# A two-block transformer layer in one kernel: x comes in turned as well, and the first norm reads it from memory instead of transposing it on TensorE

## The chip, the cores and the metric

The kernel runs on one core of a Trainium2 chip. The metric is the device time of one execution in microseconds (us), lower is better. The median of three runs of the kernel before is 2863.72 us (2861.49 to 2864.27).

## The reference

The input x has 256 tokens of 2048 features, everything in float32. Two transformer blocks follow each other. Only the first norm and the projection behind it matter here; the rest is named in a word.

```python
def rms_norm(x, g):
    y = xf * lax.rsqrt(jnp.mean(xf * xf, axis=-1, keepdims=True) + NORM_EPS)
    return (y * g.astype(jnp.float32)).astype(x.dtype)

h = rms_norm(x, mix_pre_g[l])
proj = h @ w_in[l]                                  # 2048 x 7168
q_da, k_da, v_da, f_hg, q_hg, i_hg, g_hg = jnp.split(proj, IN_SPLITS, axis=-1)
...                                                 # differential attention, hgrn2, w_out, x = x + norm
m = rms_norm(mem, mem_norm_g[l])                    # 256 rows of memory, for the cross attention
...                                                 # cross attention, ffn, then the second block
```

The weights are about 510 MB in all, read once.

## The kernel before

**Precision.** Each float32 weight tile is split into a high part (RH, a rounded copy made by ScalarE) and a low part (RL = RAW - RH, made by VectorE, for a few slots by GpSimd), and the activations likewise (AH and AL, side by side in A_HL). A product is made of high x (high and low) and low x high.

**Slots.** The weights are cut into slots of 512 KB in the order of use; the table `slots` sets the order of everything. Slots 0 to 7 are q0 (two passes of four slots, each slot four blocks of 128 features by 256 columns), 8 to 15 are k0, 16 to 23 are v0, then q1, k1, v1 and so on. For each slot SyncE issues a load into one of three RAW buffers, once the low part of the slot three before it is made; ScalarE makes RH (four buffers, free once the slot four before is multiplied), VectorE makes RL, TensorE multiplies. In `by_feature` (q, k) an even slot runs its 8 high matmuls of 512 columns first and then its 8 low ones of 256, an odd slot the low ones first, so that two slots' high matmuls stand together. In `by_token` (v) all parts alternate.

**The ring.** So a slot's load waits for the slot three before: load, high part, low part, next load. ScalarE and VectorE run three slots ahead of TensorE (`LA = 3`).

**Side tasks.** Other work is cut into tasks that `yield` the slot number behind which each piece stands on its engine (`sides.behind(i)`). `SETUP = first("k0")` is 8. `row_task(0)` squares x and makes 1/rms of each token, turned over tokens by two transposes, and copied to RR; the evictions of q0 multiply by RR. `setup_task` loads tables and makes the attention bias (a 12 KB store and a 1 MB load back by GpSimd's queue). `mem_task` norms the memory rows.

**The first norm.** `norm(0)` on TensorE turns x over, 32 transposes of 128x128 into PSUM, as the four column parts of x land; ScalarE makes AH = x * gain and VectorE AL from PSUM. The scale 1/rms is applied later, when results leave PSUM. In the order of issue x (8 loads of 256 KB) stands ahead of the first weights:

```python
for c in range(4):
    cs = slice(512 * c, 512 * c + 512)
    for b in range(2):
        g.dma_start(X[:, b, cs], xv[:, b, cs]).then_inc(s_x[c], 16)
for i, (src, per, w) in enumerate(slots):
```

**PSUM.** q0's two passes fill banks 0, 1 and 2, 3. Pass 0 of k0 goes to banks 4, 5; its pass 1 (slot 12 on) takes banks 0, 1 and waits for the eviction of q0's pass 0; v0 (slot 16 on) waits for that of pass 1. In the kernel before both evictions stand on VectorE behind slot 7 (after the low part of slot 10).

Of the kernel before, what the change touches and what calls it, by code (L numbers as in the profile page):

```python
# [7 lines left out]
F32 = mybir.dt.float32  # L8
# [5 lines left out]
P = 128  # L14
# [62 lines left out]
def build(nc, A, out, scratch):  # L77
    ctx = ExitStack()
    with ctx:
# [140 lines left out]
        on_pool = {i for n in ("q0", "cq", "co0", "co1", "Fg0", "K0", "Hg0") for i in groups[n][1:2]}  # L220
# [4 lines left out]
        s_x = [sem(f"x_loaded_{c}") for c in range(4)]  # L225
# [166 lines left out]
        MEM = U(4, 2).rearrange("p (b d) -> p b d", b=2)  # L392
        ODA = U(3).rearrange("p (b h d) -> p b h d", b=2, h=8)
# [70 lines left out]
        def tensor(g):  # L464
# [13 lines left out]
            def wait_unit(name, p=0):  # L478
                if name in norm_of:
                    if p == 0:  # L480
                        g.wait_ge(s_nlo, 8 * norm_of[name] + 2)
                elif (name, p) in before:
                    for s, v in free_of[before[name, p]]:
                        g.wait_ge(s, v)
# [7 lines left out]
            def by_feature(name, HL, ready=None):  # L492


                for p, ids in enumerate(passes[name]):
                    banks, k = unit[name, p], 0
                    wait_unit(name, p)
                    for i in ids:
                        hi, lo = parts(i)

                        for high in ((True, False), (False, True))[(i - ids[0]) % 2]:
# [14 lines left out]
                            if high == (i - ids[0]) % 2:  # L516
# [64 lines left out]
            def norm(n):  # L581
                banks = NORM_BANKS[n]

                def turn_over(i, blk):
# [4 lines left out]
                    if n == 0:  # L589
                        g.wait_ge(s_x[i // 2], 32)  # L590
                    elif i // 2 < 3:
# [9 lines left out]
                if n:  # L601
                    for i in range(8):
                        turn_over(i, 0)
                for i in range(8):
                    if not n:
                        turn_over(i, 0)
                    turn_over(i, 1)
# [4 lines left out]
            def row_task(n):  # L612
                yield first(NORMED[n]) + 6
# [253 lines left out]
            norm(0)  # L867
# [64 lines left out]
        def scalar(g):  # L932
# [46 lines left out]
            def norm(n, H, next_slot):  # L979
                gain = ("mix_pre_g", "cross_pre_g", "ffn_pre_g", "norm_mix_pre_2", "norm_ffn_pre_2")[n]  # L980
                free = (None, "wo3", "cq", "Fu10", "yb3")[n]
                if not n:
                    g.wait_ge(s_gains, 16)
                else:
                    g.wait_ge(s_slot, last(free) + 1)
                for i in range(8):
                    if i == 2:
                        upto(next_slot + 1)
                    g.wait_ge(s_tr, 8 * n + i + 1)
                    for c in range(2):  # L990
                        t = act(H[:, 2 * i + c, :], PS[:, NORM_BANKS[n][i], c * T:c * T + T], scale=gcol(gain, 2 * i + c))
                    t.then_inc(s_nhi, 1)

# [8 lines left out]
            def row_task(n):  # L1002
                at = first(NORMED[n])
                ss = stat(f"row_ssq{n}", 4).rearrange("p (b h) -> p b h", b=2)
                for q, (half, b) in enumerate(X_HALF):
                    yield at + q
                    if 4 * n + q:
                        g.wait_ge(s_rsq, 4 * n + q)
                    act(SP4, X[:, b, 1024 * half:1024 * half + 1024], ACT.Square,
                        accum=ss[:, b, half:half + 1]).then_inc(s_rsq, 1)  # L1010
                yield at + 5
# [24 lines left out]
            def mem_task():  # L1036
                ss, r = stat("mem_ssq", 2), stat("mem_scale", 2)
                for b in range(2):
                    yield SETUP + 4 + 2 * b
                    g.wait_ge(s_memld, 64)  # L1040
                    act(U(6 + b), MEM[:, b, :], ACT.Square, accum=ss[:, b:b + 1]).then_inc(s_mem_a, 1)
                for b in range(2):
                    yield SETUP + 9 + 2 * b
# [211 lines left out]

            g.dma_start(EYE[:, :], A["c_eye"]).then_inc(s_eye, 16)
            g.dma_start(GC[:, :], A["gains"]).then_inc(s_gains, 16)
            norm(0, AH, 0)
# [116 lines left out]
        def vector(g):  # L1375
# [31 lines left out]
            def through(name, evict=None):  # L1407
                for p, ids in enumerate(passes[name]):
                    for i in ids:
# [3 lines left out]
                        if name in NORMED and i == last(name):  # L1413
# [21 lines left out]
            def norm(n, H, L, next_slot):  # L1435
                gain = ("mix_pre_g", "cross_pre_g", "ffn_pre_g", "norm_mix_pre_2", "norm_ffn_pre_2")[n]
                for i in range(8):
# [6 lines left out]
                    t.then_inc(s_nlo, 1)  # L1444

# [18 lines left out]
            def row_task(n):  # L1464
                ss, total = stat(f"row_ssq{n}", 4).rearrange("p (b h) -> p b h", b=2), stat(f"row_sum{n}", 2)
                yield first(NORMED[n]) + 4
                g.wait_ge(s_rsq, 4 * n + 4)
                step(red(total, ss, ALU.add))
                mean(stat(f"row_mean{n}", 2), total, D).then_inc(s_rsum, 1)

# [27 lines left out]
            def mem_task():  # L1498
                yield SETUP + 7
# [255 lines left out]
            def gla_inputs(j):  # L1755
                return [(s_z_v, 11 + 3 * j), (s_free_v, read_v[f"Q{j}"])]

            sides = Sides(row_task(0), setup_task(), mem_task(), *[head_task(h) for h in range(8)], f_task(0), f_task(1),
                          head_norm_task(0), head_norm_task(1),
# [102 lines left out]
            norm(0, AH, AL, 0)  # L1862
            for j in range(2):
                through(f"q{j}", rowed(U(0)[:, 1024 * j:1024 * j + 1024], 0, 0.125))
# [84 lines left out]
        def gpsimd(g):  # L1949
# [36 lines left out]
            def row_task(n):  # L1986
                yield first(NORMED[n]) + 4.5
# [12 lines left out]
            def mem_task():  # L2000
                yield SETUP + 7
# [81 lines left out]
            upto(1)  # L2083
# [109 lines left out]
```

## Time and profile before

| | us |
|---|---|
| median of three runs | 2863.72 |
| the profiled execution, its own time | 2862.28 |
| its span, first to last instruction | 2860.4 |
| TensorE busy | 2820.0 (99%) |
| VectorE busy | 1761.5 (62%) |
| ScalarE busy | 1400.5 (49%) |
| GpSimd busy | 99.0 (3%) |
| TensorE busy in the first 200 us | 188.0 |

The profile is of one execution. The span leaves out 1.88 us around the instructions. Times in the rows are us from the first instruction; "idle before" in square brackets is the time an engine did nothing before the row, and behind the arrow what ended it. Matmul rows give the time to the modelled end of the last one; what one costs in a stream is the distance of starts: from 25.08 to 28.73 us 16 matmuls of 512 columns, 0.228 us each.

### The profile page before, as it was taken

How to read it: one execution, taken by the hardware profiler on the slowest of the kernel's cores; microseconds unless marked ns; L12 is line 12 of the kernel's file. 1: busy time of each engine (PE TensorE's matmuls, PEld its weight loads, DVE VectorE, ACT ScalarE, POOL GpSimd, SP SyncE). 2: the span in 40 equal slices, each digit the busy share in tenths (PEclk: the TensorE clock that was granted, in tenths of full speed). 3: DMA queues.
4: the chain of work that ended last, by engine and by line, in shares of the span. 5: the costliest groups of instructions: out<-in, count | busy, mean ns of one | idle time of the engine just before them, and what ended most of it. 6: DMA issues, size and time to landing. Idle time of an engine off the chain costs nothing.

```text
span 2860.4 us, 37283 instructions
## 1 busy us (share of the span) xinstructions
PE 2820.0 (99%) x15236; PEld 2434.3 (85%) x15236; DVE 1761.5 (62%) x1973; ACT 1400.5 (49%) x1707; POOL 99.0 (3%) x72
## 2 busy tenths in 40 slices
PE   8999999999999999999999999999999999999998
PEld 7888888788888888887888887888878888888886
DVE  5678875666645565566668755666566555655555
ACT  5655454664444443445545545454454444444443
POOL 0000000110000000002001000000010000000001
PEclk9999999999999999999999999999999999999999
DMA  7555456456666666655554565665555666556654
GB/s 248 164 161 169 133 177 194 154 184 182 188 203 189 186 195 191 191 175 172 175 157 148 174 187 154 192 198 191 193 183 178 200 195 192 179 188 204 189 183 162
DMA packets 432090, 520.56 MB, mean 182 GB/s; under 512 B 18032, under 2 KB 346144, under 8 KB 431280
## 3 DMA queue, kind: packets, MB, share of 16 engines
q1 hardware_dynamic: 430304, 510.52, 57.6%
q0 software_dynamic: 1328, 7.42, 0.8%
q8 instruction: 120, 1.97, 0.3%
q14 instruction: 50, 0.41, 0.0%
q10 hardware_dynamic: 288, 0.24, 0.0%
HBM read 516.01 MB, written 2.11 MB: 181 GB/s over the span
## 4 chain that ended last, share of the span: by engine, by line
PE 92%; DVE 3%; DMA 2%; issue 1%; ACT 1%; POOL 0%; SPq 0%; DVEq 0%; ACTq 0%; POOLq 0%
PE PS L467 91%; DMA RAW<-in_w_in 2%; DVE RL L1380 1%; DVE X L1386 1%; DMA RAW<-in_w_ffn_out 1%; PE PS L470 1%; ACT RH L937 1%; DVE AR L1380 0%; POOL ST L1984 0%; ACT SP L937 0%; DVE A_HL L1386 0%; POOL RL L1961 0%; SPq L2118 0%; ACT AR L937 0%; ACT B_HL L937 0%
## 5 line engine op out<-in xcount | busy, mean ns | idle before, releaser
L1380 DVE TENSOR_TENSOR RL<-RAW,RH 128x1024 fp32r<-128x1024 f32 x954 | 1162.7, 1231 | 879.1 <-ACT RH L937 875.8
L937 ACT ACTIVATE RH<-RAW 128x1024 fp32r<-128x1024 f32 (+1 forms) x961 | 1004.4, 1057 | 961.9 <-PE PS L467 556.3
L467 PE MATMUL PS<-A_HL,RH 128*128 128x512 f32 (+1 forms) x3280 | 792.5, 392 | 2.5 <-issue 1.5
L467 PEld LDWEIGHTS PS<-A_HL,RH 128*128 128x128 f32 (+1 forms) x3280 | 601.0, 188 | 122.6 <-issue 3.0
L467 PE MATMUL PS<-RH,A_HL 128*128 128x512 f32 x1728 | 538.7, 390 | 1.6 <-DVE RL L1380 1.6
L467 PE MATMUL PS<-B_HL,RH 128*128 128x512 f32 x1856 | 444.3, 391 | 0.5 <-DVE B_HL L1386 0.5
L467 PE MATMUL PS<-A_HL,RL 128*128 128x256 f32 (+1 forms) x3280 | 437.4, 284 | 1.6 <-POOL RL L1961 0.8
L467 PEld LDWEIGHTS PS<-A_HL,RL 128*128 128x128 f32 (+1 forms) x3280 | 421.2, 190 | 19.5 <-DVE RL L1380 1.6
L467 PEld LDWEIGHTS PS<-B_HL,RH 128*128 128x128 f32 x1856 | 340.9, 188 | 66.6 <-DVE B_HL L1386 0.7
L467 PEld LDWEIGHTS PS<-RH,A_HL 128*128 128x128 f32 x1728 | 324.4, 188 | 69.8 <-DVE RL L1380 2.4
L467 PE MATMUL PS<-RL,A_HL 128*128 128x512 f32 x864 | 336.2, 389 | 0.0
L467 PE MATMUL PS<-RH,B_HL 128*128 128x512 f32 x832 | 258.4, 390 | 0.6 <-DVE RL L1380 0.6
L467 PEld LDWEIGHTS PS<-B_HL,RL 128*128 128x128 f32 x1856 | 238.1, 191 | 8.9
L1380 DVE TENSOR_TENSOR AR<-PS,AR 128x512 f32<-128x512 f32 (+2 forms) x230 | 158.8, 695 | 137.4 <-ACT AR L937 122.4
L467 PE MATMUL PS<-B_HL,RL 128*128 128x256 f32 x1856 | 242.1, 283 | 0.0
L937 ACT ACTIVATE AR<-PS 128x512 f32<-128x512 f32 (+1 forms) x186 | 113.8, 614 | 225.8 <-PE PS L467 223.7
L467 PEld LDWEIGHTS PS<-RL,A_HL 128*128 128x128 f32 x864 | 162.3, 188 | 33.4 <-issue 0.2
L467 PEld LDWEIGHTS PS<-RH,B_HL 128*128 128x128 f32 x832 | 156.2, 188 | 34.0 <-DVE RL L1380 1.6
L467 PE MATMUL PS<-RL,B_HL 128*128 128x512 f32 x416 | 161.9, 389 | 0.0
L1380 DVE TENSOR_TENSOR AR<-AR 128x512 f32<-128x512 f32 (+3 forms) x181 | 131.9, 763 | 3.2
L937 ACT ACTIVATE AR<-AR 128x1024 f32<-128x1024 f32 (+2 forms) x82 | 84.2, 1035 | 54.7 <-DVE AR L1380 51.6
L467 PE MATMUL PS<-AR 128*128 128x64 f32 (+6 forms) x722 | 96.2, 292 | 2.4 <-ACT AR L937 1.1
(105 smaller groups left out, 992.2 us busy)
## 6 DMA issues: line engine op xcount, KB each, us to landing
RAW<-in_w_in SPq DMA_DIRECT2D x288, 512.0 KB, 3.8
RAW<-in_w_ffn_in SPq DMA_DIRECT2D x176, 512.0 KB, 4.5
RAW<-in_w_ffn_out SPq DMA_DIRECT2D x88, 512.0 KB, 4.7
RAW<-in_w_ffn_gate SPq DMA_DIRECT2D x88, 512.0 KB, 4.4
RAW<-in_w_ffn_up SPq DMA_DIRECT2D x88, 512.0 KB, 4.5
RAW<-in_w_ffn_down SPq DMA_DIRECT2D x88, 512.0 KB, 4.7
RAW<-in_w_out SPq DMA_DIRECT2D x64, 512.0 KB, 4.4
RAW<-in_w_branch_b SPq DMA_DIRECT2D x32, 512.0 KB, 4.4
```

Of the source, the lines that this page charges most:

```text
L467: return g.matmul(o, l, r, start=start, stop=stop, skip_group_check=True)
L470: return g.transpose(o, i, ident)
L937: return g.activation(o, i, f, bias=bias, scale=scale, accum_out=accum)
L1380: return g.tensor_tensor(o, a, b, f)
L1386: return g.scalar_tensor_tensor(o, a, s, b, f0, f1)
```

## The change

The host also passes x turned (`x_turned`, 128 partitions by 16 blocks by 256 tokens). Four loads of 512 KB bring it into XT, which shares its room with the memory rows loaded later; each stands ahead of one of the first four slots of weights. `first_norm` on ScalarE and VectorE reads XT in place of PSUM and takes up the slots' high and low parts in between; TensorE has no transposes left there. x itself (for the squares and the residual) comes in as four loads of 512 KB behind slots 4 to 7. Slots 1 and 3 run their high matmuls first. Slot 1's low part goes from GpSimd to VectorE. ScalarE runs one tiny activation ahead, for the table. The row scale's pieces stand 2 to 2.5 slots later, q0's evictions at 8.5 and 9.5 (`q0_task`), the memory rows' loads behind slots 12, 14, 16 and 18 instead of 11 to 14, and their norm later. The gains are loaded ahead of the identity.

```diff
-        on_pool = {i for n in ("q0", "cq", "co0", "co1", "Fg0", "K0", "Hg0") for i in groups[n][1:2]}
+        on_pool = {i for n in ("cq", "co0", "co1", "Fg0", "K0", "Hg0") for i in groups[n][1:2]}
+        XT = U(4, 2).rearrange("p (k t) -> p k t", t=T)
...
-                        for high in ((True, False), (False, True))[(i - ids[0]) % 2]:
+                        turned = (i - ids[0]) % 2 == 1 and i > 3
+                        for high in (not turned, turned):
...
             def row_task(n):
-                yield first(NORMED[n]) + 6
+                yield first(NORMED[n]) + (6, 8.5)[n == 0]
...
-            norm(0)
             by_feature("q0", A_HL, normed(0))
...
+            def first_norm():
+                g.wait_ge(s_gains, 16)
+                for i in range(8):
+                    g.wait_ge(s_xt[i // 2], 16)
+                    for c in range(2):
+                        t = act(AH[:, 2 * i + c, :], XT[:, 2 * i + c, :], scale=gcol("mix_pre_g", 2 * i + c))
+                    t.then_inc(s_nhi, 1)
+                    if i % 2 and i < 7:
+                        upto(i // 2)
...
+            g.wait_ge(s_init, 1)
+            act(stat("table", 1), NEG[:, 0:1]).then_inc(s_table, 1)
+            first_norm()
...
+            def first_norm():
+                for i in range(8):
+                    g.wait_ge(s_nhi, i + 1)
+                    for c in range(2):
+                        t = stt(AL[:, 2 * i + c, :], XT[:, 2 * i + c, :], gcol("mix_pre_g", 2 * i + c),
+                                AH[:, 2 * i + c, :].bitcast(F32), ALU.mult, ALU.subtract)
+                    t.then_inc(s_nlo, 1)
+                    if i % 2 and i < 7:
+                        upto(i // 2)
...
+            def q0_task():
+                for p in range(2):
+                    yield SETUP + 0.5 + p
+                    rowed(U(0)[:, 0:1024], 0, 0.125)(unit["q0", p], p, low_sum["q0", p])
...
             for i, (src, per, w) in enumerate(slots):
+                if i < 4:
+                    ks = slice(4 * i, 4 * i + 4)
+                    g.dma_start(XT[:, ks, :], xt[:, ks, :]).then_inc(s_xt[i], 16)
...
+                if 4 <= i < 8:
+                    half, b = X_HALF[i - 4]
+                    hs = slice(1024 * half, 1024 * half + 1024)
+                    g.dma_start(X[:, b, hs], xv[:, b, hs]).then_inc(s_x, 16)
                 if i == 10:
+                    g.wait_ge(s_nlo, 8)
...
-                if 11 <= i < 15:
+                if i in (12, 14, 16, 18):
```

On SyncE's queue, which issues the loads of x (X), turned x (in_x_turned), weights (RAW) and memory rows (in_mem), this stood at the start before:

```order
L2118 DMA X<-in_x 128x512 x8
L2125 DMA RAW<-in_w_in 128x4x256 x11
L2127 DMA AR<-in_c_hot 32x384
L2128 DMA AR<-in_c_dead 8x384
L2129 DMA AR<-in_rel_bias 32x8
L2130 DMA AR<-in_lambdas 128x256
L2131 DMA AR<-in_c_mask 128x1024
```

and now, up to the same place:

```order
L2141 DMA AR<-in_x_turned 128x1024
L2147 DMA RAW<-in_w_in 128x4x256
...
L2141 DMA AR<-in_x_turned 128x1024
L2147 DMA RAW<-in_w_in 128x4x256 x2
L2151 DMA X<-in_x 128x1024
L2147 DMA RAW<-in_w_in 128x4x256
...
L2151 DMA X<-in_x 128x1024
L2147 DMA RAW<-in_w_in 128x4x256 x3
L2154 DMA AR<-in_c_hot 32x384
```

Pieces of turned x alternate with slots 0 to 3, pieces of x with slots 5 to 8; the bytes ahead of the small tables are 2 MB more than before.

On ScalarE the start was this (A_HL the norm's high part, RH the slots' high parts, SP the squares of x):

```order
L937 ACT_TABLE_LOAD
L937 ACTIVATE A_HL<-PS,GC 128x256 x4
L937 ACTIVATE RH<-RAW 128x1024 x2
L937 ACTIVATE A_HL<-PS,GC 128x256 x12
L937 ACTIVATE RH<-RAW 128x1024 x2
L937 ACTIVATE SP,ST<-X 128x1024
```

and is now:

```order
L933 ACT_TABLE_LOAD
L933 ACTIVATE ST<-NEG 128x1
L933 ACTIVATE A_HL<-AR,GC 128x256 x4
L933 ACTIVATE RH<-RAW 128x1024
L933 ACTIVATE A_HL<-AR,GC 128x256 x4
L933 ACTIVATE RH<-RAW 128x1024
...
L933 ACTIVATE A_HL<-AR,GC 128x256 x4
L933 ACTIVATE RH<-RAW 128x1024 x3
L933 ACTIVATE SP,ST<-X 128x1024
```

Four pieces of the norm stand ahead of each of the first four slots' high parts, and the first square of x stands behind the high part of slot 5, where it stood behind that of slot 3.

On VectorE q0's two evictions (AR<-PS,AR and AR<-AR,RR) stood together behind the low part (RL) of slot 10:

```order
L1380 TENSOR_TENSOR RL<-RAW,RH 128x1024 x3
L1380 TENSOR_TENSOR AR<-PS,AR 128x512
L1386 SCALAR_TENSOR_TENSOR AR<-AR,RR 128x512
L1380 TENSOR_TENSOR AR<-PS,AR 128x512
L1386 SCALAR_TENSOR_TENSOR AR<-AR,RR 128x512
L1380 TENSOR_TENSOR RL<-RAW,RH 128x1024 x3
```

Now the first stands behind the low part of slot 12 and the second behind that of slot 13:

```order
L1388 TENSOR_TENSOR RL<-RAW,RH 128x1024 x3
L1388 TENSOR_TENSOR AR<-PS,AR 128x512
L1394 SCALAR_TENSOR_TENSOR AR<-AR,RR 128x512
L1388 TENSOR_TENSOR RL<-RAW,RH 128x1024
L1388 TENSOR_TENSOR AR<-PS,AR 128x512
L1394 SCALAR_TENSOR_TENSOR AR<-AR,RR 128x512
```

So the bank that slot 12 takes on TensorE is freed by two instructions that stand behind slot 12's own low part.

## Rows read from the trace of the kernel before

**Rows 1.** Waits of TensorE from 130 us on: total us, times, longest us

```profile
PE PS L470 <- DVE X L1386: 11.6, 13, 1.9
...
PE PS L467 <- DVE RL L1380: 0.6, 2, 0.3
```

**Rows 2.** Chain of waits, first 130 us: start us, us, what

```profile
23.68 5.27 DMA RAW<-in_w_in
...
38.30 9.45 DMA RAW<-in_w_in
...
62.34 7.85 DMA RAW<-in_w_in
...
72.59 25.84 PE PS L467 x116
```

**Rows 3.** Timeline of TensorE, 6 to 35 us: start us, us, engine, line, what

```profile
6.64 1.94 PE L470 MATMUL PS<-EYE,X 128*128 128x128 f32 x8 [6.64 <-DMA X<-in_x]
...
8.50 2.84 PEld L470 LDWEIGHTS PS<-EYE,X 128*128 128x128 f32 x16 [0.32 <-DMA X<-in_x]
...
11.89 1.09 PE L470 MATMUL PS<-EYE,X 128*128 128x128 f32 x8 [0.31 <-DMA X<-in_x]
14.52 2.08 PE L467 MATMUL PS<-A_HL,RH 128*128 128x512 f32 x8 [1.54 <-issue]
...
25.08 3.82 PE L467 MATMUL PS<-A_HL,RH 128*128 128x512 f32 x16
28.73 2.08 PE L467 MATMUL PS<-A_HL,RL 128*128 128x256 f32 x16
30.64 3.82 PE L467 MATMUL PS<-A_HL,RH 128*128 128x512 f32 x16
```

**Rows 4.** Timeline of TensorE at its next two waits (slots 13 and 19)

```profile
52.33 1.11 PE L467 MATMUL PS<-A_HL,RL 128*128 128x256 f32 x8
54.20 1.21 PE L467 MATMUL PS<-A_HL,RL 128*128 128x256 f32 x8 [0.76 <-DVE RL L1380]
...
70.61 0.39 PE L467 MATMUL PS<-RH,A_HL 128*128 128x512 f32 x1
72.59 0.50 PE L467 MATMUL PS<-RH,A_HL 128*128 128x512 f32 x1 [1.60 <-DVE RL L1380]
```

**Rows 5.** Timeline of ScalarE (ACT) and VectorE (DVE), 7 to 43 us

```profile
7.81 1.28 ACT L937 ACT_TABLE_LOAD   x1 [7.81 <-PE PS L470]
9.11 1.57 ACT L937 ACTIVATE A_HL<-PS,GC 128x256 fp32r<-128x256 f32 x4
13.36 1.06 ACT L937 ACTIVATE RH<-RAW 128x1024 fp32r<-128x1024 f32 x1 [2.69 <-DMA RAW<-in_w_in]
14.77 1.06 ACT L937 ACTIVATE RH<-RAW 128x1024 fp32r<-128x1024 f32 x1 [0.35 <-DMA RAW<-in_w_in]
...
9.98 1.66 DVE L1386 SCALAR_TENSOR_TENSOR A_HL<-PS,GC,A_HL 128x256 fp32r<-128x256 f32 x4 [9.98 <-ACT A_HL L937]
14.45 1.23 DVE L1380 TENSOR_TENSOR RL<-RAW,RH 128x1024 fp32r<-128x1024 f32 x1 [2.81 <-ACT RH L937]
...
41.49 0.69 DVE L1386 SCALAR_TENSOR_TENSOR AR<-AR,RR 128x512 f32<-128x512 f32 x1
```

**Rows 6.** Loads issued at 36.45 and at 40.88 us: count, size, us to landing

```profile
RAW<-in_w_in SPq DMA_DIRECT2D x1, 512.0 KB, 8.5
...
RAW<-in_w_in SPq DMA_DIRECT2D x1, 512.0 KB, 10.9
```

**Rows 7.** Windows: us, each engine's busy time (x instructions), granted clock, DMA share, GB/s

```profile
5.00:10.00 5.00, 3.36 (x15) 3.07 (x16) 0.02 (x1) 2.17 (x4) 0.00 (x0) 1.00 0.97 305
...
40.00:50.00 10.00, 10.00 (x58) 8.28 (x58) 5.80 (x7) 2.48 (x3) 0.00 (x0) 1.00 1.03 369
...
1335.00:1340.00 5.00, 3.98 (x17) 3.58 (x18) 4.79 (x8) 4.12 (x10) 2.73 (x2) 0.50 0.01 2
```

**Rows 8.** Timeline of TensorE in the last of these windows

```profile
1335.65 1.97 PE L470 MATMUL PS<-EYE,X 128*128 128x128 f32 x8 [1.61 <-DVE X L1386]
```

## What the change should do, said before it ran

> **What bounds the kernel now.** I read the page's busy times first: TensorE works 2820.0 of 2860.4 us, so only work or idle time of TensorE that goes away shortens the kernel. The list of its waits from 130 us on names no load: the largest entry is the residual additions between stages, 11.6 us in 13 waits, and the slots' low parts cost 0.6 us in 2 [rows 1]. The change touches none of that. Then I read the chain of waits over the first 130 us. Until 72.59 us it runs through loads of weights and the conversions behind them, one load for every three slots, and from 72.59 on it is TensorE's own [rows 2]. So the question is when TensorE is through with slot 18 and goes on with slot 19, now at 72.59 us. All behind that moves as one piece.
>
> TensorE's timeline shows how it gets there. It multiplies its first weights at 14.52 us, after transposes that begin at 6.64 [rows 3]. It waits for the low part of slot 13 until 54.20 and for that of slot 19 until 72.59 us [rows 4]. Sixteen high matmuls take 25.08 to 28.73, 0.228 us each; sixteen low ones 28.73 to 30.64, 0.119 each; so a slot is 5.56 / 2 = 2.78 us [rows 3]. The first row of sixteen is the high parts of slots 3 and 4, so slot 4 begins at 25.08 + 8 x 0.228 = 26.9 us. The two waits: eight low matmuls from 52.33 are issued by 53.29 and the next begins at 54.20, 0.9 us; the matmul behind that of 70.61 is due at 70.84 and comes at 72.59, 1.75 us [rows 4]. From 26.9 to 72.59 are 45.7 us, thus 43.05 of work and 2.65 of waits. Slot 12's low matmuls begin at 52.33, its high ones 1.8 earlier, at 50.5: 23.6 us behind slot 4, eight slots and 1.36 us of small things between them.
>
> **The start, term by term.** Before, x lands in four parts of 512 KB: the first ends the wait at 6.64, the second at 8.50, the last at 11.89 us [rows 3]; slots 0 and 1 land at 13.36 and 14.77 [rows 5]. The third I put between its neighbours, 10.2. The changed queue holds pieces of the same size in another order, so I give them these landings in turn: turned x part 0 at 6.6, slot 0 at 8.5, part 1 at 10.2, slot 1 at 11.9, part 2 at 13.4, slot 2 at 14.8, and part 3 at 16.2, one step of 1.42 us further, which is 512 KB at the 369 GB/s of a full queue [rows 7].
>
> ScalarE: four pieces of the norm took 1.57 us from PSUM. From SBUF no row shows them; 1.06 us, what as many columns cost in one high part, and 1.57 bound them, and I take 1.5, near the row that also has four instructions. A high part takes 1.06 [rows 5]. So the norm's first part ends at 8.1, the high part of slot 0 at 8.5 + 1.1 = 9.6; the further parts of the norm end at 11.7, 14.9 and 17.7, the high parts of slots 1 to 3 at 13.0, 16.0 and 18.8. VectorE adds 1.23 us for a low part: 10.8, 14.2, 17.2 and 20.0; its 1.66 us of the norm [rows 5] fit into each gap.
>
> TensorE begins at 9.6 us in place of 14.52. Now the clock. The first eight transposes take 1.94 us, the last eight 1.09 [rows 3]. In a later window with a granted clock of 0.50, which is 1.2 GHz, eight of the same take 1.97 [rows 7, 8]. So the first ones ran at 1.2 GHz, though the row from 5 to 10 us says 1.00 [rows 7], and the last at 2.4. The clock rose between 8.6 and 11.9 us, 2.0 to 5.3 after TensorE began; I take 3.9. That time was spent on transposes that are not on the path of any weights' matmul; now the first slots' matmuls pay it. Half clock for 3.9 us loses 1.95 us; the bounds are nothing and, for a rise after twice as long, 3.9.
>
> The Trainium skill, "TensorE: Matmul & The Clock Gate" (part 1), states that the throttled state is the default and that activity lifts it; the transposes agree (1.94 against 1.09 us), the granted clock of that window does not. By the page slot 4 comes at 22.7 us, by the window's row at 21.6.
>
> Slot 4 then begins at 9.6 + 4 x 2.78 + 1.95 = 22.7 us. Slots 1 to 3 are due at 14.3, 17.1 and 19.9, behind their high parts. Against 26.9 that is **4.2 us**. Two of the edits are inside this number: the table load, 1.28 us of ScalarE [rows 5], is done before anything lands; in its old place it would move slot 0's high part by 1.3 us less the 0.4 of slack there. And slot 1 no longer waits for GpSimd.
>
> **The two later waits.** The slots are now due at 25.5 (5), 28.2, 31.0 (7), 33.8, 36.6 (9), 39.8 (10), 43.5 (11), 22.7 + 23.6 = 46.3 (12), 49.1 (13), and slot 19 at 22.7 + 43.05 = 65.75. The loads: slot 3's is issued at 10.8, behind slot 0's low part. From there the queue is full at a piece every 1.4 us: slot 3 lands at 17.6, slot 4 at 19.0, a piece of x, slot 5 at 21.8, x, slot 6 at 24.6, x, slot 7 at 27.4, x, slot 8 at 30.2, slot 9 at 31.6. Slots 5, 7 and 9 need their low part first, 2.3 us behind the landing: 24.1, 29.9 (a square of x on ScalarE, costed like a high part and a bit, ends at 27.6) and 34.9 (the last square ends at 32.6). The smallest margin is 1.1 us, at slot 7. So the 2 MB more lie beside TensorE's work: two pieces are 2.84 us, a slot 2.78.
>
> Slot 13's load is issued behind the low part of slot 10, at about 36.4. In the fullest stretch before it took 10.9 us [rows 6]; even so its low part is there at 49.6, due 49.1, a wait of 0.5. With the memory rows later, two pieces of them less are ahead, and I take 0. Slot 19's load follows the low part of slot 16, which can be made once slot 12 is multiplied: 49.1 + 2.3 = 51.4. With the 7.85 us of before, beside the bias table's 1 MB [rows 2], it is ready at 61.6, with 10.9 at 64.6, due 65.75. So both waits go, **2.65 us**.
>
> **At no cost.** Row scale, memory norm and tables move on engines with room. The memory norm's last piece on ScalarE stands at slot 21.5, and TensorE turns these rows over behind slot 25.5, four slots or 11 us later; without that cover its 2 us would show. x itself is awaited by ScalarE's squares alone, whose delay is in the margins above. What is late next is q0's eviction, rival 1.
>
> **Sum.** 4.2 + 2.65 = 6.85 us off the profiled execution, 2862.28 - 6.85 = 2855.4 (its span 2853.6). The median of the runs shown stands 1.44 above it: 2856.9 us. About 0.2%, 5.7 us, is what a measurement of this kernel can tell from no change.
>
> **Rivals.** (1) The bank. Slot 12 takes the bank of q0's first pass, whose eviction, two instructions of 0.7 us [rows 5], now stands behind slot 12's own low part. So slot 12 can't begin until 2.3 + 1.4 = 3.7 us after its weights land. Its load is issued at 34.9; before it took 9.45 us [rows 2], and then TensorE begins at 48.05 instead of 46.3: a new wait of 1.75, gain 5.1, 2858.6 us. It decides from a landing of 7.7 us on. For it: the small tables are still ahead, and slot 11 right behind them took 8.5 us [rows 6]. Against it: no memory rows are ahead. (2) The waits at slots 13 and 19 keep their size, as the loads take up the lead: gain 4.2, 2859.5 us. For it: 2 MB more; against it: the margins above. (3) The clock. It rises after 7.8 us: 1.95 less, 2858.9. It is high at once: slot 4 follows the high part of slot 3, 18.8 + 2.78 = 21.6, gain 7.95, 2855.8. (4) Slower: the pieces of x between slots 4 and 8 share the transfer with the weights, and landings grow to the 9.45 and 10.9 us of the full stretch before. A link of the ring, three slots, takes landing + 2.3 us, TensorE 8.35 for them, so above 6.05 us the ring falls behind. There are five links to slot 19: at 7.4 us on average the gain is gone, and at 9.45 they lose 17 us less 2 of margins, 2856.9 + 15 = 2872 us. For it: the queue is full for 15 us. Against it: the link at 23.68 took 5.27 us [rows 2], and in my schedule slot 6 lands 4.6 us after its issue. (5) No change: behind 72.59 something waits for a thing that the start doesn't move. No wait of [rows 1] speaks for it; 2863.7.
>
> **Chances.** Forecast 0.55, rival 1 0.15, rival 2 0.10, late clock 0.07, clock at once 0.05, rival 4 0.05, rival 5 0.03. The range runs from 2854.3, the clock at once and 1.5 us for a start or landings better than I took, to 2861.0, rival 2 with half the late clock, and leaves out rivals 4 and 5 and the tails of the others. Faster than 2858.0 are the forecast, the clock at once and some of the rivals that are near the bound: 0.6; within 0.2%: 0.33; slower: 0.07.
>
> **What the next profile would show.** No transposes ahead of the first matmul, which stands at 9.6 us; its eight high ones in about 3.7 us in place of 2.08; slot 4's at 22.7; no wait at slots 13 and 19; slot 19 near 65.8. I am wrong if the queue doesn't hold 1.4 us per piece from 17 to 32 us, if slot 12 waits for VectorE's eviction, or if the first matmuls run at another clock.

## The result and the profile after

| | before | changed |
|---|---|---|
| median, us | 2861.49 (9 runs, 2860.80 to 2864.36) | 2853.27 (9 runs, 2850.48 to 2857.92) |
| the profiled execution, us | 2862.28 | 2852.19 |
| its span, us | 2860.4 | 2850.4 |

The ratio of changed to before is 0.9971, with a 95% interval of 0.9961 to 0.9981: faster, by 8.2 us. The direction came out as forecast, and the time did not: 2853.27 lies 3.6 us below the forecast 2856.9 and 1.0 us below the range. Of the 3.6 us, 2.2 are the kernel before, whose nine runs have a lower median than the first three (2863.72 to 2861.49). The other 1.4 are a gain of 8.2 in place of 6.85. Read as gains on 2863.72, the range ran from 2.7 to 9.4 us, and 8.2 lies inside it: what puts the time outside is the shift of the kernel before, and the mechanism is off by 1.4 us.

The page of the changed kernel gives busy time, share of the span and instructions of each engine:

```profile
PE 2814.0 (99%) x15204; PEld 2430.1 (85%) x15204; DVE 1762.5 (62%) x1974; ACT 1401.4 (49%) x1708; POOL 96.9 (3%) x71
```

TensorE has 6.0 us less to do than before and is still busy 99% of the time. Its timeline over the first 60 us (start us, us, engine, line, what, idle before) is the view that answers to [rows 3] and [rows 4]:

```profile
7.75 3.51 PE L468 MATMUL PS<-A_HL,RH 128*128 128x512 f32 x8 [7.75 <-ACT RH L933]
11.10 1.11 PE L468 MATMUL PS<-A_HL,RL 128*128 128x256 f32 x8
12.05 2.00 PE L468 MATMUL PS<-A_HL,RH 128*128 128x512 f32 x8
...
20.43 2.00 PE L468 MATMUL PS<-A_HL,RH 128*128 128x512 f32 x8
...
36.35 0.41 PE L471 MATMUL PS<-EYE,SP 128*128 128x128 f32 x2 [0.87 <-ACT SP L933]
...
54.23 2.00 PE L468 MATMUL PS<-A_HL,RH 128*128 128x512 f32 x8
56.07 0.39 PE L468 MATMUL PS<-RH,A_HL 128*128 128x512 f32 x1
```

Read it as landmarks. Slot 0's high matmuls begin at 7.75 us and take 3.51 us; slot 4's begin at 20.43 (before, 26.9); the row scale's transposes begin at 36.35 after a wait of 0.87 us that nobody forecast; slot 15's last high matmuls begin at 54.23. Neither slot 13 nor slot 19 is waited for. Before, the row that answers to 54.23 was this one of TensorE's timeline:

```profile
60.83 2.00 PE L467 MATMUL PS<-A_HL,RH 128*128 128x512 f32 x8
```

So 6.6 us are won by slot 15, and slot 19's wait of 1.75 is won behind it. The chain of waits over the first 130 us shows both in one place (start us, us, what). Changed:

```profile
14.66 4.78 DMA RAW<-in_w_in
...
21.81 7.64 DMA RAW<-in_w_in
...
34.13 1.63 POOL ST L2007
35.79 0.42 ACT SP L933
...
36.35 0.41 PE PS L471 x2
36.76 53.18 PE PS L468 x258
89.94 0.44 PE PS L471 x4
```

Before, where that chain came to the same four transposes:

```profile
98.43 0.44 PE PS L470 x4
```

The four transposes moved from 98.43 to 89.94 us, **8.49 us**. Loads stood in the chain until 62.34 + 7.85 = 70.19 before [rows 2]; now the last one in it lands at 29.45, and from 36.76 on it is TensorE's own. The spans differ by 10.0 us, so 1.5 us more come behind 130 us. They aren't from the start: behind the norm near 590 us the weights' matmuls begin at 596.53 us before and at 588.31 now, 8.22 apart. Near 2137 us TensorE waits 0.94 us for a later row scale in the one execution and not in the other, which accounts for 1.1 us. Before:

```profile
2136.09 1.11 PE L467 MATMUL PS<-B_HL,RL 128*128 128x256 f32 x8
2138.14 0.41 PE L470 MATMUL PS<-EYE,SP 128*128 128x128 f32 x2 [0.94 <-ACT SP L937]
```

Changed:

```profile
2127.57 1.12 PE L468 MATMUL PS<-B_HL,RL 128*128 128x256 f32 x8
2128.52 0.38 PE L471 MATMUL PS<-EYE,SP 128*128 128x128 f32 x2
```

In the one execution of each kernel below this wait is 0.67 to 1.03 us where the kernel before was altered and nothing to 0.85 us where the changed one was; whether the change has a part in it is not shown. The last 0.4 us appear behind 2820 us.

ScalarE's timeline shows why TensorE began at 7.75:

```profile
1.67 1.28 ACT L933 ACT_TABLE_LOAD   x1 [1.67 <-PEq L2213]
...
5.00 1.70 ACT L933 ACTIVATE A_HL<-AR,GC 128x256 fp32r<-128x256 f32 x4 [1.83 <-DMA GC<-in_gains]
6.61 1.04 ACT L933 ACTIVATE RH<-RAW 128x1024 fp32r<-128x1024 f32 x1
7.93 1.71 ACT L933 ACTIVATE A_HL<-AR,GC 128x256 fp32r<-128x256 f32 x4 [0.28 <-DMA AR<-in_x_turned]
```

The first part of the norm started at 5.00, released by the gains (turned x was already there), and slot 0's weights were there when it ended. The forecast had 6.6 and 8.5 for those two. The windows of 2 us tell that the queue moved more in the same time (us, busy time of PE, PEld, DVE, ACT and POOL, granted clock, DMA share, GB/s). Before:

```profile
4.00:6.00 2.00, 0.00 (x0) 0.00 (x0) 0.00 (x0) 0.00 (x0) 0.00 (x0) 1.00 0.98 284
```

Changed:

```profile
4.00:6.00 2.00, 0.00 (x0) 0.00 (x0) 0.06 (x1) 1.00 (x3) 0.00 (x0) 1.00 1.08 385
```

284 against 385 GB/s at a full DMA share in both. Over the longer stretch from 2 to 10 us it is 282 against 359. The experiments ask first what makes this difference.

### The profile page after: what moved, and what is told of

It is laid out like the page before. It is cut to its first block, busy times and chain, and to the rows that moved or that the text cites. A ratio compares the mean times of both kernels' runs of the same rounds, so it can differ in the third digit from the quotient of the medians.

```text
span 2850.4 us, 37224 instructions
## 1 busy us (share of the span) xinstructions
PE 2814.0 (99%) x15204; PEld 2430.1 (85%) x15204; DVE 1762.5 (62%) x1974; ACT 1401.4 (49%) x1708; POOL 96.9 (3%) x71
## 4 chain that ended last, share of the span: by engine, by line
PE 93%; DVE 3%; DMA 2%; ACT 1%; issue 1%; POOL 0%; DVEq 0%; SPq 0%; ACTq 0%
PE PS L468 92%; DVE RL L1388 1%; DVE X L1394 1%; DMA RAW<-in_w_ffn_out 1%; PE PS L471 1%; DMA RAW<-in_w_in 1%; DVE AR L1388 0%; ACT RH L933 0%; ACT SP L933 0%; POOL ST L2007 0%; DVE A_HL L1394 0%; DMA AR<-in_x_turned 0%; DMA RAW<-in_w_cq 0%; ACT AR L933 0%; POOL RL L1984 0%
```

## Experiments

Each kernel has one profiled execution, so I compare landmarks: H0, H4 and H15 are the starts of the high matmuls of slots 0, 4 and 15. The changed kernel run again shows how far they can be trusted. A table behind the last experiment has all kernels side by side.

### What made the first pieces land sooner

**xt_2kb.** Each piece of turned x in two loads of 256 KB, as x came before; ScalarE waits for both.

```diff
-                    g.dma_start(XT[:, ks, :], xt[:, ks, :]).then_inc(s_xt[i], 16)
+                    for k in (4 * i, 4 * i + 2):
+                        g.dma_start(XT[:, k:k + 2, :], xt[:, k:k + 2, :]).then_inc(s_xt[i], 16)
```

> Each 512 KB piece of turned x comes in as two loads of two blocks each, so a partition's stretch is 2 KB, as x had it before, and there are eight loads of 256 KB. Packet theory (the start gained more than forecast because x moved in 2 KB stretches before and turned x in 4 KB ones): the rate from 2 to 8 us falls from 281 to 385 GB/s to about 213 to 361, the first matmul moves from 7.75 to between 9 and 9.6 us. Count theory (eight loads land later than four, whatever their stretch): the same. Rival (the rate came from neither, but from the order of the queue): first matmul within 0.3 us of 7.75.

Measured: 2854.03 us, H0 8.16, H4 20.96, H15 54.16, and the same window:

```profile
4.00:6.00 2.00, 0.00 (x0) 0.00 (x0) 0.00 (x0) 0.59 (x2) 0.00 (x0) 1.00 1.05 374
```

374 GB/s lies within what kernels with the changed kernel's loads show from 4 to 6 us (360 in short_warm to 387), so stretches of half the size and twice the loads are not the cause of 284. From 2 to 10 us they may cost something: 342 GB/s against 345 to 359, and H0 is 0.2 to 0.4 us later than in four kernels with the same start (7.75 to 7.98).

**xt_half_rows.** Also eight loads of 256 KB, but in 4 KB stretches, as each load fills 64 partitions.

```diff
+                    for r in (0, 64):
+                        g.dma_start(XT[r:r + 64, ks, :], xt[r:r + 64, ks, :]).then_inc(s_xt[i], 16)
```

> Each 512 KB piece of turned x comes in as two loads of 64 partitions each, in stretches of 4 KB: eight loads of 256 KB. Packet theory: the first matmul stays within 0.3 us of 7.75, the rate from 4 to 10 us near 385 GB/s. Count theory: it moves to 9 us or later, as with the 2 KB stretches.

Measured: 2856.84 us, H0 9.79, H4 24.28, H15 58.90; TensorE waits 0.53 us at slot 3 and 1.30 at the row scale. Two windows:

```profile
4.00:6.00 2.00, 0.00 (x0) 0.00 (x0) 0.00 (x0) 0.00 (x0) 0.00 (x0) 1.00 1.02 199
6.00:8.00 2.00, 0.00 (x0) 0.00 (x0) 0.30 (x1) 1.24 (x4) 0.00 (x0) 1.00 1.13 298
```

A full DMA share carries only 199 and 298 GB/s. It is no part of the change, but the largest effect of a load's shape in this study. The Trainium skill, "DMA: Bandwidth & Descriptors" (Rules for kernel authors), advises one transfer over 128 partitions instead of two over disjoint halves, as both halves use the same 16 engines. The trace agrees with the advice; it shows more than a lack of gain, a loss of 2.0 us at H0 and 4.7 at H15.

**x_4kb.** The kernel before, with x in four loads of 512 KB (1024 columns, so 4 KB stretches) in place of eight of 256 KB.

> The kernel before, with x in four loads of 512 KB (1024 columns, stretches of 4 KB) in place of eight of 256 KB with 2 KB; transposes wait for their half of the columns. Packet or count theory: the last piece of x lands about 1.9 us earlier than at 11.88, near 10 us, slot 0 near 11.5 instead of 13.36, and the first weights' matmul comes 1 to 2 us before 14.52. Rival (the order of the queue or the kernel's start sets the rate): slot 0 lands within 0.4 us of 13.36.

Measured: 2864.18 us against 2862.13 of the kernel before on the same chip, one run each. The window from 4 to 6 us, and ScalarE's row where slot 1's weights land:

```profile
4.00:6.00 2.00, 0.00 (x0) 0.00 (x0) 0.00 (x0) 0.00 (x0) 0.00 (x0) 1.00 0.85 221
13.88 1.06 ACT L937 ACTIVATE RH<-RAW 128x1024 fp32r<-128x1024 f32 x1 [0.42 <-DMA RAW<-in_w_in]
```

In this window x is slow in 4 KB stretches too, so stretch and number of loads don't make the 284. They are not without effect, though: from 2 to 10 us the rate rises from 282 to 310 GB/s, slot 1 lands 0.9 us sooner (13.88 in place of 14.77 [rows 5]) and H0 is 13.56 in place of 14.52, close to the 1 to 2 us expected of them. A new wait of 1.89 us at the row scale takes that back by slot 15 (60.80).

**gains_second.** The changed kernel with the identity loaded ahead of the gains, as before.

```diff
-            g.dma_start(GC[:, :], A["gains"]).then_inc(s_gains, 16)
             g.dma_start(EYE[:, :], A["c_eye"]).then_inc(s_eye, 16)
+            g.dma_start(GC[:, :], A["gains"]).then_inc(s_gains, 16)
```

> The changed kernel with the identity loaded ahead of the gains, as before. The norm's first piece waits for the gains, which landed at 5.10 us when they were first and at 6.73 in the kernel before. If the gains are on the path, ScalarE's first norm piece moves from 5.00 to about 6.7 and the first matmul from 7.75 to about 9.4, slot 4 from 20.43 to about 22. If the rate of the queue is what matters alone, the first matmul stays within 0.5 us of 7.75.

Measured: 2852.86 us, H0 8.96, H4 22.73, H15 55.48; 368 GB/s at 4 to 6 us. On ScalarE:

```profile
6.21 1.70 ACT L933 ACTIVATE A_HL<-AR,GC 128x256 fp32r<-128x256 f32 x4 [3.04 <-DMA GC<-in_gains]
```

The norm starts 1.21 us later and so do H0 (1.2) and H15 (1.25). A line of the diff that the forecast costed at nothing is worth 1.2 us at these landmarks. The median is that of one run and does not tell 1.2 us.

**turned_first.** All four pieces of turned x ahead of slot 0.

> The changed kernel with the four pieces of turned x all ahead of slot 0. Order theory (the queue is slow, 284 GB/s from 4 to 6 us, where one tensor's loads follow each other, and 385 where they alternate with weights): the rate from 4 to 8 us falls below 330 GB/s. Source theory (the 256 rows of x are what is slow to read or to write, whatever stands beside them): it stays near 385. Either way slot 0 lands after four pieces instead of two, near 10.7 us, and the first matmul comes at about 12 us instead of 7.8; with no wait between the first slots left, slot 4 comes near 23 us instead of 20.4 to 21.4.

Measured: 2857.51 us (before, on the same chip, 2863.42), H0 11.48, H4 24.59, H15 57.57.

```profile
4.00:6.00 2.00, 0.00 (x0) 0.00 (x0) 0.39 (x1) 1.32 (x4) 0.00 (x0) 1.00 1.06 416
```

The rate is higher than in the changed kernel, so it isn't the alternation with weights that makes the queue fast. What alternation does is to bring slot 0 forward: without it H0 is 3.7 us and H15 3.3 us later than in the changed kernel. Against the kernel before, the turned copy without alternation still wins most: H0 is 3.0 us earlier, slots 13 and 19 are not waited for, and the four late transposes stand at 93.28, 5.2 us earlier.

**x_among.** The kernel before, with the parts of x ahead of slots 0 to 3, so alternation without turned x.

> The kernel before with the four parts of x, still in eight loads of 256 KB, each pair ahead of one of the slots 0 to 3; transposes and all else as before. Order theory: the rate from 2 to 10 us rises from 213, 284, 361, 268 to about 281, 385, 385, 386 GB/s. Source theory: it stays below 340 on average, as the same bytes of x move. The last part of x lands behind slots 0 to 2, at about 14.5 us (fast) or 16 (slow), so TensorE begins its weights at 15.5 or later against 14.52 before: the order alone, without the turned x, gains nothing.

Measured: 2862.02 us against 2863.42. Windows at 326 GB/s (4 to 6 us); transposes of the four parts at 6.53, 9.99, 12.86 and 15.62, H0 at 17.24; no waits at slots 13 and 19; the four late transposes at 97.62 in place of 98.43. 326 is nearer to 284 than to 385, though half the bytes are weights. The order of loads without the turned copy makes H0 2.7 us later, since all transposes have to be over before the first matmul, and then wins 0.8 us in all because the later waits are gone. So of the 8.5 us at the late transposes the turned copy wins about 5.2 without the order, the order 0.8 without the copy, and both together 2.5 more than that sum, each from one execution.

**pitch_8kb.** The changed kernel, with turned x stored as 256 rows of 8 KB (x's own layout) in place of 128 rows of 16 KB. Sizes, stretches and order stay.

```diff
-            xt = A["x_turned"].rearrange("p (k t) -> p k t", t=T)
+            xt = A["x_turned"].rearrange("(h p) (k t) -> p h k t", p=P, t=T)
...
-                    g.dma_start(XT[:, ks, :], xt[:, ks, :]).then_inc(s_xt[i], 16)
+                    g.dma_start(XT[:, ks, :], xt[:, i // 2, 4 * (i % 2):4 * (i % 2) + 4, :]).then_inc(s_xt[i], 16)
```

> The changed kernel with turned x stored in memory as 256 rows of 8 KB, as x is, in place of 128 rows of 16 KB; the loads are the same size, in the same stretches of 4 KB. If the pitch of 8 KB in memory is what slows x, the rate from 4 to 8 us falls from 385 to near 284 and the first matmul comes 1 us or more later than 7.75 to 7.96. Otherwise within 0.3 us of these.

Measured: 2852.59 us, H0 8.85, H4 22.72, H15 55.48.

```profile
4.00:6.00 2.00, 0.00 (x0) 0.00 (x0) 0.00 (x0) 0.20 (x1) 0.00 (x0) 1.00 0.91 279
```

In this window the rate falls back to that of the kernel before, 279 against its 284, by the layout of the source alone; from 2 to 10 us it is 321, about half-way between 282 and 359. The norm starts 0.8 us later, and slot 0's weights are now awaited, until 7.69, so H0 is 1.1 us later. How rows of 8 KB in memory slow a load is not shown.

**x_wide.** The reverse: the kernel before, with x stored as 128 rows of 16 KB.

```diff
-            xv = A["x"][0].rearrange("(b p) d -> p b d", p=P)
+            xv = A["x_wide"].rearrange("p (b d) -> p b d", b=2)
```

> The kernel before, unchanged but for how x lies in memory: a copy with 128 rows of 16 KB (both tokens of a partition side by side) in place of 256 rows of 8 KB; the same eight loads of 256 KB in stretches of 2 KB. Layout theory (turned x moved faster mainly because its rows lie 16 KB apart): the rate from 4 to 6 us rises from 284 GB/s to 350 or more, x's first part lands at 5.5 instead of 6.54 us, slot 0 at about 12.2 instead of 13.36, the first weights' matmul comes at about 13.4 instead of 14.52, and the kernel gains up to 1 us. Rival (many small loads are what slows it): slot 0 within 0.4 us of 13.36.

Measured: 2862.74 us (10 runs) against 2865.93, ratio 0.9991 (0.9982 to 1.0). 376 GB/s at 4 to 6 us, 315 from 2 to 10. TensorE:

```profile
5.38 3.65 PE L470 MATMUL PS<-EYE,X 128*128 128x128 f32 x16 [5.38 <-DMA X<-in_x_wide]
...
13.90 2.14 PE L467 MATMUL PS<-A_HL,RH 128*128 128x512 f32 x8 [0.38 <-issue]
```

x's first part lands at 5.38, before at 6.64 [rows 3], and H0 moves from 14.52 to 13.90. So the layout is worth 1.3 us at the first landing and 0.6 at H0 here, 1.1 at H0 in pitch_8kb. For x that is no more than the 0.9 us of x_4kb: layout and size of the loads both count, and neither alone makes the rate of the changed kernel. The whole kernel gains too little to tell from nothing.

### The new wait at the row scale

**again.** The changed kernel once more.

> The changed kernel once more, unchanged, to see how far its landmarks vary from one execution to the next: first matmul at 7.75 us, slot 4 at 20.43, row transposes at 36.35 behind a wait of 0.87, row transposes of slot block q1 at 89.94. If a difference between kernels in a single profile is to mean anything, these move by less than about 0.5 us.

Measured: 2850.44 us (before, same chip, 2864.54); H0 7.84, its eight matmuls 3.75, H4 20.90, H15 53.67, and no wait at the row scale. H15 moved by 0.56 us with nothing changed, so smaller differences there tell nothing from one execution.

**row_later.** The transposes of the row scale half a slot later on TensorE.

```diff
-                yield first(NORMED[n]) + (6, 8.5)[n == 0]
+                yield first(NORMED[n]) + (6, 9)[n == 0]
```

> The changed kernel with TensorE's two row transposes half a slot later, behind slot 9's high matmuls. Theory: the wait of 0.87 us for ScalarE's spread row scale at 36.35 us is a price of the later row scale; the scale is ready at 36.2 and the transposes now come at about 38, so the wait goes and slot 19 comes 0.7 to 0.9 us earlier. Rival: the loads take the lead back (a wait for a low part at slot 9, 11 or 13 of 0.5 us or more), gain 0.3 us or less.

Measured: 2854.69 us; H0 7.96, H4 21.42, no such wait, H15 54.18.

The wait depends on when TensorE arrives and on when the row scale is ready. It was 0.87 us with H4 at 20.43 and 0.27 at 20.96 (xt_2kb), none at 20.90 (again) and at 21.42, and 1.30 at 24.28 in xt_half_rows, where x itself came late. ScalarE's last piece of the scale shows the second half. Changed and again:

```profile
35.79 0.41 ACT L933 ACTIVATE SP<-ST 128x256 f32<-128x256 f32 x1 [2.32 <-POOL ST L2007]
35.23 0.42 ACT L933 ACTIVATE SP<-ST 128x256 f32<-128x256 f32 x1 [2.32 <-POOL ST L2007]
```

The scale stands behind slot 8's high part, whose weights landed at 29.47 in the one and 28.90 in the other. So of the 0.87 us about 0.5 are an early TensorE and 0.6 a late scale, less the 0.1 that again had to spare.

What moves H4 by up to 1.1 us between executions with H0 within 0.23 us is how long the first matmuls ran at half clock: H4 - H0 less 4 x 2.79 us was 1.5, 1.9, 2.3 and 2.4 in the four kernels of the same start (changed, again, row_later, mem_early). Slot 15 then begins at 54.23, 53.67, 54.18 and 54.30: in the changed kernel's execution the wait took back what the clock had given. Row_later doesn't show what removing the wait is worth, as its TensorE came too late to meet one, and so did mem_early's, without that edit.

### The clock at the start

**warm.** 26 products of 128x128x128 on a constant buffer ahead of everything on TensorE, 52 matmuls in the trace; no output reads them.

```diff
+            g.wait_ge(s_init, 3)
+            for _ in range(26):
+                mm(PS[:, 7, 0:P], SM[:, 0:P], SM[:, 0:P], True, True)
```

> The changed kernel with 26 matmuls of 128x128 on a constant tile on TensorE ahead of the first weights, their result unread. Clock theory: the first eight high matmuls take 2.0 us instead of 3.51, and slot 4 begins up to 1.6 us earlier, near 18.9, where ScalarE's high part of slot 3 ends at 16.1. But the row transposes still wait until 36.2, so the wait there grows from 0.87 to about 2.4 us and slot 19 moves by less than 0.3 us. Rival (the wait at the row scale moves along with TensorE): slot 19 comes 1.5 us earlier.

Measured: 2855.66 us. H0 9.87, its eight matmuls in 2.10 us, H4 21.14, H15 54.20, and behind it a wait of 3.55 us at slot 19, whose load took 10.24 us beside the bias table. The clock is up when slot 0 comes, but these matmuls end too late, so H4 is no earlier. The row scale isn't waited for, against the expected 2.4 us, because TensorE came no earlier. The slow load need not come from the edit: with H15 at 54.23 the changed kernel has no such wait.

**warm_row_later.** The same with row_later's edit.

> Both edits: the 26 matmuls ahead and the row transposes half a slot later. If the two waits are independent, slot 19 comes earlier by 0.9 us (row scale) plus up to 1.6 us (clock), 2.5 in all. If the loads are then the limit (low parts of slots 7 and 9 were made at 27.5 and 33.8 us, where TensorE would come at 27.3 and 32.9), only 1.2 to 1.6 us in all are gained.

Measured: 2852.85 us; H0 9.13 (2.09 us), H4 20.40, waits of 0.42, 0.23 and 0.62 us at 41.47, 64.09 and 67.73, H15 53.70.

**short_warm.** 14 products, so 28 matmuls, and row_later's edit: as much as fits ahead of slot 0.

> The changed kernel with 14 matmuls on the constant tile ahead (28 instructions; 52 ran until 9.1 us and held the first weights up) and the row transposes half a slot later. If the clock is up before 7.8 us, the first eight high matmuls take 2.1 us from 7.8 us on, and slot 4 comes at 18.9 to 19.5 us instead of 20.4 to 21.5. The loads then limit: waits for low parts at slots 9 to 13 and 19 to 20 take back part of it, as with 52 instructions (0.42, 0.23 and 0.62 us). Slot 16's first matmul at 54 to 55.5 instead of 56.07, a gain of 0.5 to 1.5 us, about 2852 us median against 2853.3; against the kernel before a ratio of 0.9965. Rival: the loads are the whole limit behind slot 9 and nothing is gained, ratio 0.9971.

Measured: 2855.1 us (5 runs) against 2865.93, ratio 0.9966 (0.9952 to 0.9979), which can't be told from the changed kernel's 0.9971. TensorE's timeline:

```profile
1.53 5.40 PE L468 MATMUL PS<-SM 128*128 128x128 f32 x28 [1.53 <-POOL SM L2108]
8.16 2.09 PE L468 MATMUL PS<-A_HL,RH 128*128 128x512 f32 x8 [1.22 <-ACT RH L936]
...
19.53 2.00 PE L468 MATMUL PS<-A_HL,RH 128*128 128x512 f32 x8
...
28.73 1.21 PE L468 MATMUL PS<-A_HL,RL 128*128 128x256 f32 x8 [0.68 <-DVE RL L1391]
...
41.79 1.21 PE L468 MATMUL PS<-A_HL,RL 128*128 128x256 f32 x8 [0.69 <-DVE RL L1391]
...
54.06 2.00 PE L468 MATMUL PS<-A_HL,RH 128*128 128x512 f32 x8
...
65.07 0.50 PE L468 MATMUL PS<-RH,A_HL 128*128 128x512 f32 x1 [0.85 <-DVE RL L1391]
```

This profile is of the slowest of the five executions, 2858.7 us. The lost clock is regained in full (2.09 us for what took 3.51) and slot 4 begins at 19.53, 0.9 us ahead of the changed kernel. At slot 15 the lead is 0.17 us: two waits for low parts, 0.68 and 0.69, have eaten it. Behind that come 0.85 at 65.07 and 1.42 for a table of the attention at 82.27, and the four late transposes stand at 92.70, 2.8 us behind the changed kernel's. All three executions with H4 ahead of 20.9 (changed, warm_row_later, this one) met waits ahead of slot 20; how much of that is due to the early start, and how much to slow loads of that execution, one profile each doesn't tell.

### The two later waits

**mem_early.** The changed kernel with the memory rows behind slots 11 to 14, as before.

```diff
-                if i in (12, 14, 16, 18):
-                    b, hs = i // 16, slice(512 * (i % 4), 512 * (i % 4) + 1024)
+                if 11 <= i < 15:
+                    b, hs = (i - 11) // 2, slice(1024 * (i % 2), 1024 * (i % 2) + 1024)
```

> The changed kernel with the memory rows loaded behind slots 11 to 14, as before, in place of 12, 14, 16 and 18. Spread theory (half of the 2.65 us of the two later waits goes because the memory rows are spread out): slot 13 or slot 19 has a wait of 0.5 us or more again. Lead theory (they go because TensorE and the loads both started earlier and the ring had room): no wait at slot 13 above 0.2 us and, with the bias table's 1 MB alone beside slot 19, none there.

Measured: 2852.6 us; H0 7.98, H4 21.54, H15 54.30, and no wait at slots 13 and 19. So spreading the memory rows is not needed to remove those waits. What is left is that the loads of weights run further ahead of TensorE. x_among agrees, with the memory rows as before: slot 4's matmuls begin at 29.2, 2.3 us later than in the kernel before, slot 0's weights are there by 10.44 instead of 13.36, and both waits are gone. It was close at slot 19. In the changed kernel VectorE makes its low part here, and TensorE comes to it at 64.23:

```profile
62.54 1.23 DVE L1388 TENSOR_TENSOR RL<-RAW,RH 128x1024 fp32r<-128x1024 f32 x1 [3.62 <-ACT RH L933]
```

**All kernels side by side.** The rate is in GB/s over 2 to 10 us, all else in us; H4 of the four upper kernels is worked out from a row of sixteen, and the last column is the start of the four late transposes. Of `before` and `changed` it is the profiled execution. Each row is one execution.

| | rate | H0 | H4 | H15 | late transposes |
|---|---|---|---|---|---|
| before | 282 | 14.52 | 26.9 | 60.83 | 98.43 |
| x_4kb | 310 | 13.56 | 26.0 | 60.80 | 97.65 |
| x_wide | 315 | 13.90 | 26.3 | 60.38 | 96.35 |
| x_among | 307 | 17.24 | 29.2 | 61.92 | 97.62 |
| changed | 359 | 7.75 | 20.43 | 54.23 | 89.94 |
| again | 357 | 7.84 | 20.90 | 53.67 | 89.35 |
| row_later | 351 | 7.96 | 21.42 | 54.18 | 89.89 |
| mem_early | 352 | 7.98 | 21.54 | 54.30 | 90.18 |
| xt_2kb | 342 | 8.16 | 20.96 | 54.16 | 89.87 |
| gains_second | 361 | 8.96 | 22.73 | 55.48 | 91.18 |
| pitch_8kb | 321 | 8.85 | 22.72 | 55.48 | 91.35 |
| turned_first | 371 | 11.48 | 24.59 | 57.57 | 93.28 |
| xt_half_rows | 237 | 9.79 | 24.28 | 58.90 | 94.61 |
| warm | 353 | 9.87 | 21.14 | 54.20 | 95.36 |
| warm_row_later | 349 | 9.13 | 20.40 | 53.70 | 90.89 |
| short_warm | 345 | 8.16 | 19.53 | 54.06 | 92.70 |

## Why the forecast was right in kind and wrong in size

- **What bounds the kernel.** Held. The gain is that of TensorE's idle time and transposes before slot 19, and all behind moved as one piece: 8.49 us at 90 us, 8.22 at 590, 8.2 in the median.
- **The start, landings: this step failed.** "I give them these landings in turn: turned x part 0 at 6.6, slot 0 at 8.5." The norm could start by 5.00, and slot 0 was there by 6.6: 1.6 and 1.9 us sooner. The rest of the queue was as early: part 1 landed at 7.91 in place of 10.2, slot 4 at 16.47 in place of 19.0. The landings were taken from loads of x, in rows of 8 KB, in twice as many loads of half the size, and with the identity ahead of the gains. With slot 0's weights no longer last, the gains and the norm's first part came on the path, which the forecast had off it. In rows of 8 KB the changed kernel's H0 is 1.1 us later, with the gains second 1.2 us; in both the norm's first part was released by the gains, so the two need not add up. Twice the loads of half the size is worth 0.2 to 0.4. No kernel undid all, and a split of the 1.85 us between 9.6 and 7.75 is not shown.
- **The clock.** Right as a mechanism: eight high matmuls took 3.51 us against 3.7 forecast, and short_warm shows the same eight in 2.09 once TensorE has worked before. From H0 to H4 the loss was 1.5 us in the profiled execution, 1.9, 2.3 and 2.4 in the three others of this start, against 1.95 forecast. The Trainium skill, "TensorE: Matmul & The Clock Gate" (part 1), has the throttled state as the default; the matmuls agree, while the windows' granted clock said 1.00 throughout. Believing the matmul's duration rather than that column was right. In the kept traces the record of the granted clock begins at 10.85 us (changed), 11.79 (again), 12.79 (row_later) and 13.07 (mem_early), where the matmuls of each become quick, and the 1.00 ahead of it stands for no record.
- **Sum of the start.** 26.9 to 20.43 is 6.5 us, not 4.2: 1.85 from the landings, 0.45 from the clock. The 0.45 is luck of this execution: the four of this start lose 2.0 us on average.
- **The norm from SBUF** was taken at 1.5 us for four pieces, bounds 1.06 to 1.57; it takes 1.70 to 1.71, above both bounds. Its first part is on the path to H0, where the excess is 0.2 us; the others cost nothing visible, as TensorE at half clock was slower than ScalarE over slots 0 to 3.
- **At no cost: a miss.** The row scale was costed at nothing. In the profiled execution it is a wait of 0.87 us, because TensorE arrives 2.3 us earlier than in my timetable and the scale came 0.6 us later than in the second execution, which has no wait; with H4 at the forecast 22.7 there is none either (gains_second, pitch_8kb).
- **The two later waits** went, 0.9 + 1.75 us, as forecast, but in part for another reason. The forecast set slot 13's wait to nothing because the memory rows are later, and mem_early shows that this is not needed. Slot 19 was closer than forecast: its low part was ready at 63.77 where TensorE was due at 64.23.
- **Rivals.** The bank at slot 12 (1) did not bind: TensorE runs through slots 11 and 12 from 43.10 on. Rival 2 fell. Of rival 3 neither end came: the loss was 1.5 to 2.8 us in all kernels with turned x in which nothing kept TensorE busy ahead. The slower ring (4) did not come, as slots 5 to 9 were never waited for; in short_warm, with TensorE earlier still, slots 7 and 11 were. Its price was mis-stated: by its own sum five links lose the gain at 7.8 us on average and not at 7.4, which leaves out the 2 us of margins. Rival 5 fell.
- **The sum after the fact:** 6.5 + 0.9 + 1.75 - 0.87 = 8.3 us, against 8.49 measured at the late transposes and 8.2 in the medians.

What stays open: how the 1.85 us divide between layout, gains and the rest when they act together. Why rows of 8 KB are read more slowly. Whether a start earlier than slot 4 at 20.9 could be kept, by moving the row scale and the tables further back together, was not tried.

## What to carry to other kernels

Take the landing of a load from a load whose source has the same layout and whose size is the same, and count every small load that the first instruction needs: the order of two small ones was worth 1.2 us at the first matmul here. Remove what must be finished for all of the input before the first matmul (turned_first, 5.2 us of the 8.5 at the late transposes), and load the first weights and the first piece of input ahead of the rest, in alternation. The alternation alone gave 0.8 us (x_among), and 3.3 on top of the other. When the start gets faster, look for what TensorE now meets too early: a side task that was free can turn into a wait. Work put ahead to raise the clock brought slot 4 forward by 0.9 us and slot 15 by 0.2, and nothing that the medians show.

## What the runs showed of the hardware that was not expected

- From 4 to 6 us, loads from rows of 8 KB in memory ran at 221 to 284 GB/s (before, x_4kb, pitch_8kb), and at 326 where weights alternated with them (x_among), at DMA shares of 0.85 to 0.98; loads from rows of 16 KB at 360 to 416, at shares of 1.01 to 1.08. Over 2 to 10 us the gap is smaller: 282 and 315 GB/s for x, 321 and 345 to 359 for turned x, the higher of each pair in rows of 16 KB.
- Loads of 64 partitions moved 199 to 298 GB/s where those of 128 moved 385.
- Four activations of 128x256 with a scale took 1.70 us from SBUF in the changed kernel and 1.57 from PSUM in the kernel before.
- Half-clock matmuls stand in windows whose granted clock reads 1.00, at the very start: 3.51 us for eight, against 2.09. The record of the granted clock begins only where it first rises (10.85 us in the changed kernel).
- How much half clock costs at the start varies between executions: 1.5 to 2.4 us over slots 0 to 3 in four of them.
